# Down-weight low parts moved from GpSimd to VectorE, with loads, adds and normalising reordered

### What does this kernel compute?

```python
def conv_ffn(h, conv_hist, w_up, w_dw, b_dw, w_down):   # D = 1024, D_FF = 2816
    up = h @ w_up                                       # 1024 -> 5632
    ext = jnp.concatenate([conv_hist, up], axis=1)
    c = ext[:, 0:T] * w_dw[0] + ext[:, 1:T + 1] * w_dw[1] + ext[:, 2:T + 2] * w_dw[2] + b_dw
    a, b = jnp.split(c, 2, axis=-1)
    return (jax.nn.silu(a) * b) @ w_down, ext[:, -(CONV_W - 1):]

ffn, new_conv = conv_ffn(x1, conv_hist, w_up, w_dw, b_dw, w_down)
x2 = layer_norm(ALPHA * x1 + ffn + ple, ln2_g, ln2_b)
```

### What does the change do?

- The low parts of the down weights (`down_lows`, four a pair) are made by VectorE instead of GpSimd, at places of their own in VectorE's period; the fourth of a block's last pair comes ahead of `hidden_low`.
- In block 0 the adds of the down products are interleaved one by one with the lows of the weight sums, the first one ahead of the low of S2.
- At a block change the first two token loads are issued ahead of the third down load, the stores and loads of `y` are spread out, and each tile of `y` has a load semaphore of its own.
- The normalising of the block before is spread over three f (tiles 0; 1 and 2; 3; then 4; 5) instead of two.
- On ScalarE the high part of S4 comes after the first copy of the next f, and in f = 1, 2 of blocks 1 and 2 copy 1 comes ahead of `product_hi`.

```diff
@@ -2616,7 +2617,7 @@
                 r = (FIRST[b] + t) * P
                 if b > 0:
                     sp.wait_ge(st_y[t], 16 * b)
-                sp.dma_start(y[t], g["y0"][r:r + P, :]).then_inc(y_in, 16)
+                sp.dma_start(y[t], g["y0"][r:r + P, :]).then_inc(y_in[t], 16)
 
             def store_y(b, t):
                 r = (FIRST[b] + t) * P
@@ -2647,43 +2648,56 @@
 
             def even_loads(b, f, p, at_next, at_d, turning=False):
 
+                next_loads(b, f, p, 0, at_next, () if b == 0 else (A11, A22))
+                load_down(b, p, at_d, 0)
                 if turning:
                     load_y(b, 3)
-                    if BLOCKS[b] > 4:
-                        load_y(b, 4)
-                    for t in range(5, BLOCKS[b - 1]):
-                        store_y(b - 1, t)
-                    for t in range(5, BLOCKS[b]):
-                        load_y(b, t)
-                next_loads(b, f, p, 0, at_next, () if b == 0 else (A11, A22))
-                load_down(b, p, at_d, 0)
+                    store_y(b - 1, 4)
                 if b == 0:
                     store_sums(f + 1, (S3, S1, S2))
                     next_loads(b, f, p, 0, at_next, (A11, A22))
                     store_sums(f + 1, (S4,))
                 next_loads(b, f, p, 0, at_next, (A12,))
-                next_loads(b, f, p, 0, at_next, (S2, S1, S3))
+                if turning and BLOCKS[b] > 4:
+                    load_y(b, 4)
+                next_loads(b, f, p, 0, at_next, (S2,))
+                if turning:
+                    for t in range(5, BLOCKS[b - 1]):
+                        store_y(b - 1, t)
+                    for t in range(5, BLOCKS[b]):
+                        load_y(b, t)
+                next_loads(b, f, p, 0, at_next, (S1, S3))
                 load_down(b, p, at_d, 1)
                 next_loads(b, f, p, 0, at_next, (S4,))
 
             def odd_loads(b, f, p, at_next, at_d, turning=False):
 
-                turn = isinstance(f, int) and f == FT - 1
+                turn = isinstance(f, int) and f == FT - 1 and b < 2
+                if turn:
+                    load_x(b + 1, B11)
+                    load_x(b + 1, B21)
                 load_down(b, p, at_d, 2)
                 for j in range(PRODUCTS):
-                    if turn and b < 2:
+                    if turn and j > 1:
                         load_x(b + 1, j)
+                    if turning and b > 0 and j == 4:
+                        store_y(b - 1, 0)
                     next_loads(b, f, p, 1, at_next, ((A11, A22), (A12,), (), (), (S2, S1), (S3,), (S4,))[j])
-                    if j == 1 and b == 0 and not turn:
+                    if j == 1 and b == 0 and not (isinstance(f, int) and f == FT - 1):
                         store_sums(f + 1, SUMS)
                     if j == 1:
                         load_down(b, p, at_d, 3)
                     if turning and b == 0 and j > 0:
                         load_y(0, j - 1)
-                    if turning and b > 0 and 0 < j < 6:
-                        store_y(b - 1, j - 1)
-                        if j > 2:
-                            load_y(b, j - 3)
+                    if turning and b > 0 and j == 4:
+                        store_y(b - 1, 1)
+                        store_y(b - 1, 2)
+                        load_y(b, 0)
+                    if turning and b > 0 and j == 5:
+                        load_y(b, 1)
+                if turning and b > 0:
+                    store_y(b - 1, 3)
+                    load_y(b, 2)
 
             for j in (A11, A12, S1):
                 sp.sem_inc(raw_in[j], 16)
@@ -2720,7 +2734,6 @@
         @block.gpsimd
         def _(pool):
             pool.sem_inc(combined, 3 * 4)
-            pool.sem_inc(dlo, 4)
             pool.sem_inc(xlo_pool, 1)
             pool.memset(power[:, :], -0.5).then_inc(powered, 1)
             pool.wait_ge(powered, 1)
@@ -2760,12 +2773,6 @@
                     stored(S4)
                     pool.tensor_tensor(s4, a12, s2, ALU.subtract).then_inc(combined, 1)
 
-            def down_lows(b, p, parts):
-                for m in parts:
-                    pool.wait_ge(dhi, down_n(b, p, m))
-                    hi, lo = down_piece(b, p, m)
-                    pool.tensor_tensor(lo, d_raw[:, :], f32(hi), ALU.subtract).then_inc(dlo, 1)
-
             def tokens(b, roles):
                 w_ = BLOCKS[b] * TILE_X
                 for j in roles:
@@ -2791,50 +2798,22 @@
                     pool.wait_ge(centred, t + 1)
                     pool.tensor_tensor(y[t], y[t], ln_g[:, :], ALU.mult).then_inc(scaled, 1)
 
-            def even(b, f, p):
-
-                if b == 0:
-                    if not (isinstance(f, int) and f == 0):
-                        down_lows(0, p - 1, (3,))
-                        pool.wait_ge(prod, per_f(0, f, PRODUCTS, S1))
-                        combine(0, f + 1, p, 1)
-                    if not (isinstance(f, int) and f == FT - 2):
-                        combine(0, f + 2, p + 1, 0, (0, 1, 2))
-                    down_lows(0, p, (0,))
-                    if not (isinstance(f, int) and f == FT - 2):
-                        combine(0, f + 2, p + 1, 0, (3,))
-                else:
-                    if not (isinstance(f, int) and f == 0):
-                        down_lows(b, p - 1, (3,))
-                    weight_low(b, f + 1, S3)
-                    if not at_end(b, p):
-                        down_lows(b, p, (0,))
-                    weight_low(b, f + 1, S4)
-
-            def odd(b, f, p):
-
-                nb, nf = following(b, f, 1)
-                down_lows(b, p, (0, 1, 2) if at_end(b, p) else (1, 2))
-                if nb < 3:
-                    weight_low(nb, nf, S3)
-                    weight_low(nb, nf, S4)
+            def sums(f, p):
+
+                if not (isinstance(f, int) and f == 0):
+                    pool.wait_ge(prod, per_f(0, f, PRODUCTS, S1))
+                    combine(0, f + 1, p, 1)
+                if not (isinstance(f, int) and f == FT - 2):
+                    combine(0, f + 2, p + 1, 0)
 
             combine(0, 1, 0, 1)
             tokens(0, (T4,))
-            even(0, 0, 0)
-            odd(0, 1, 0)
-            for b in range(3):
-                if b > 0:
-                    down_lows(b - 1, LAST, (3,))
-                    root(b - 1, range(BLOCKS[b - 1]))
-                    even(b, 0, 0)
-                    odd(b, 1, 0)
-                with pool.Fori(0, LAST - 1) as q:
-                    even(b, 2 * q + 2, q + 1)
-                    odd(b, 2 * q + 3, q + 1)
-                even(b, FT - 2, LAST)
-                odd(b, FT - 1, LAST)
-            down_lows(2, LAST, (3,))
+            sums(0, 0)
+            with pool.Fori(0, LAST - 1) as q:
+                sums(2 * q + 2, q + 1)
+            sums(FT - 2, LAST)
+            for b in range(2):
+                root(b, range(BLOCKS[b]))
             for t in range(BLOCKS[2]):
                 offsets(2, (t,))
                 if t > 0:
@@ -2938,12 +2917,9 @@
 
             def finish_up(b, f, p, i, par):
 
-                nb, nf = following(b, f, 1)
                 begin(b, f, p, i, 0)
                 carry_out(b, f, p, i, 0)
                 copy(b, f, par, 3)
-                if nb < 3:
-                    weights(nb, nf, (S4,))
                 begin(b, f, p, i, 1)
                 carry_out(b, f, p, i, 1)
 
@@ -2979,8 +2955,11 @@
                 copy(b, f, i, 0)
                 carry_in(b, f, p, i, 0)
                 if before is not None:
+                    weights(b, f, (S4,))
                     weights(b, f, (A22,), p, i)
                     activate(*before[:4])
+                if begins and b > 0:
+                    down_highs(before[0], before[2], (3,))
                 if begins:
                     tokens(b, (T1,) if b else (T3,))
                 if at_end(b, p) and i == 1:
@@ -2988,22 +2967,26 @@
                 if more:
                     weights(nb, nf, (A11,))
                 carry_in(b, f, p, i, 1)
+                early = b > 0 and isinstance(f, int) and f in (1, 2)
+                if early:
+                    copy(b, f, i, 1)
                 if before is not None:
                     product_hi(*before[:4])
                 if begins and b > 0:
                     tokens(b, (T3,))
-                copy(b, f, i, 1)
+                if not early:
+                    copy(b, f, i, 1)
                 if i == 1:
                     down_highs(b, p, (1,))
-                elif before is not None:
+                elif before is not None and not begins:
                     down_highs(before[0], before[2], (3,))
                 if more:
                     weights(nb, nf, (A12,))
                 if begins:
                     tokens(b, (B22, T4))
+                copy(b, f, i, 2)
                 if x_next:
                     tokens(b + 1, (B11,))
-                copy(b, f, i, 2)
                 if more:
```

(69 more changed lines are left out.)

### Where does the old version spend its time?

How to read it: one execution, slowest core, us unless ns; L and a number is a source line. 1 busy time by engine, 2 the same in 40 slices (tenths; PEclk the granted TensorE clock), 3 DMA queues, 4 the chain that set the end, 5 groups by cost and what they waited for, 6 DMA issues and landing times. The chain is left out here.

```text
span 3043.4 us, 47351 instructions
## 1 busy us (share of the span) xinstructions
PE 2853.6 (94%) x14597; PEld 2481.4 (82%) x14597; DVE 2110.9 (69%) x3081; ACT 1451.0 (48%) x2947; POOL 1066.3 (35%) x816
## 2 busy tenths in 40 slices
PE   8998999999999899999899999988999997999996
PEld 6877787777777688887798988878999996888885
DVE  5635776777776444445687877797777778788776
ACT  4342555877787222222453444443544544455553
POOL 5341544766676433334433333210111111111113
PEclk9997998999999999999999999989999998999998
DMA  4226452222113333334633324344323334533331
GB/s 136 87 69 145 139 167 56 43 62 47 43 43 129 129 104 103 103 103 147 206 108 103 118 91 133 116 142 161 100 93 117 100 94 137 183 121 119 107 119 58
DMA packets 234859, 333.26 MB, mean 110 GB/s; under 512 B 66897, under 2 KB 109617, under 8 KB 233361
## 3 DMA queue, kind: packets, MB, share of 16 engines
q1 hardware_dynamic: 234736, 331.76, 35.5%
HBM read 246.05 MB, written 85.63 MB: 109 GB/s over the span
## 5 line engine op out<-in xcount | busy, mean ns | idle before, releaser
L3053 DVE TENSOR_TENSOR mx_w_lo<-ff_w_raw,mx_w_hi 128x512 fp32r<-128x512 f32 x390 | 312.3, 827 | 23.8 <-ACT mx_w_hi L2867 23.7
L2767 POOL TENSOR_TENSOR mx_odd<-ff_d_raw,mx_odd 128x512 fp32r<-128x512 f32 x66 | 91.5, 1386 | 596.1 <-ACT mx_odd L2876 595.4
L2867 ACT ACTIVATE mx_w_hi<-ff_w_raw 128x512 fp32r<-128x512 f32 x390 | 232.7, 622 | 33.9 <-POOL ff_w_raw L2755 33.9
L3110 DVE TENSOR_TENSOR ho_raw<-ho_raw,ff_d 128x512 f32<-128x512 f32 x264 | 168.3, 681 | 114.4 <-PE ff_d L86 110.0
L1567 POOL TENSOR_TENSOR at_p_lo<-at_p,at_p_hi 128x512 fp32r<-128x512 f32 (+2 forms) x160 | 187.6, 1173 | 164.1 <-ACT at_p_hi L1604 162.5
L2876 ACT ACTIVATE mx_odd<-ff_d_raw 128x512 fp32r<-128x512 f32 x66 | 41.5, 629 | 395.1 <-PE ff_d L86 389.7
L1597 ACT ACTIVATE at_p<-at_s 128x512 f32<-128x512 f32 (+1 forms) x320 | 169.9, 531 | 111.6 <-PE at_s L1793 56.4
L1709 DVE TENSOR_TENSOR at_p_lo<-at_p,at_p_hi 128x512 fp32r<-128x512 f32 (+1 forms) x160 | 187.3, 1171 | 45.2 <-ACT at_p_hi L1604 44.3
L84 PE MATMUL ff_d<-mx_odd,ff_h_hi 128*128 128x512 f32 x364 | 146.7, 403 | 40.5 <-DVE ho_raw L3110 30.2
L1604 ACT ACTIVATE at_p_hi<-at_p 128x512 fp32r<-128x512 f32 (+1 forms) x320 | 179.0, 560 | 0.0
L3086 DVE SCALAR_TENSOR_TENSOR ff_cv_a<-ff_up_a,ff_taps,ff_cv_a 128x768 f32<-128x768 f32 (+1 forms) x132 | 123.3, 934 | 55.5 <-ACT ff_cv_a L2933 28.2
(11 more groups left out here) (558 smaller groups left out, 9860.2 us busy)
## 6 DMA issues: line engine op xcount, KB each, us to landing
ff_w_raw<-in_w_ffn_p SPq DMA_DIRECT2D x216, 256.0 KB, 3.5
ff_w_raw<-scratch_sums SPq DMA_DIRECT2D x176, 256.0 KB, 3.5
ff_d_raw<-in_w_ffn_p SPq DMA_DIRECT2D x132, 256.0 KB, 2.8
scratch_sums<-ff_w_raw SPq DMA_DIRECT2D x84, 256.0 KB, 3.5
ho_raw<-in_x SPq DMA_DIRECT2D x17, 512.0 KB, 4.1
mx_m_raw<-scratch_mix_t SPq DMA_DIRECT2D x17, 512.0 KB, 5.2
scratch_x_t<-mx_work SPq DMA_DIRECT2D x17, 512.0 KB, 2.6
scratch_y<-mx_work SPq DMA_DIRECT2D x17, 512.0 KB, 2.9
```

What stands on the lines that cost most here:

```text
L2767: pool.tensor_tensor(lo, d_raw[:, :], f32(hi), ALU.subtract).then_inc(dlo, 1)
L2867: act.activation(w[j][0], raw, ACT.Copy).then_inc(whi, 1)
L3053: dve.tensor_tensor(w[j][1], raw, f32(w[j][0]), ALU.subtract).then_inc(wlo_dve, 1)
L3110: dve.tensor_tensor(y[t][:, H[i]], y[t][:, H[i]], ps_d[2 * (t % 2) + i][:, :], ALU.add)\
```

### How long did it take before?

| what | value |
|---|---|
| time, median of 3 runs | 3042.74 us (3041.82 to 3044.16) |
| profiled execution: time, span | 3045.18 us, 3043.4 us |
| TensorE busy | 2853.6 us, 94% |
| VectorE busy | 2110.9 us, 69% |
| ScalarE busy | 1451.0 us, 48% |
| GpSimd busy | 1066.3 us, 35% |
| mean granted TensorE clock | 0.97 of full speed |

### What was expected?

The prediction took TensorE to bound the feed-forward stage, so only its waits could be won. Its terms, -22 - 20 - 5 + 15 = -32 us, gave 3011 us, range 2988 to 3037.

### Faster or slower?

The edit cost 1.5% of the run time.

The kernel after takes 3089.65 us (median of 4 runs, 3084.96 to 3093.85) against 3043.42 us before: 1.0149 times the time, 95% interval 1.0133 to 1.0165. It is slower by 46 us. The profiled execution took 3089.1 us, its span is 3087.3 us.

What follows compares the result with a forecast made beforehand.

Steps and rivals of the forecast that it cites:

- the price of the lows on VectorE: Feed-forward stage: some 130 lows add 3.3 us a pair to VectorE, which still fits; 15 us charged for order.
- The term for the first adds: Block 0: adds ahead of sum lows spare TensorE one wait in each of ten pairs; 22 us off.
- The block changes: Two block changes: earlier token loads, earlier fourth down low and spread normalising win 20 of 55 us of TensorE idling.
- The later high part of S4: On ScalarE: its copies start 0.6 us sooner, against 23.0 us of TensorE waits for ff_first; 5 us off.
- The rival that the prediction named: On VectorE, 33 pairs each stall about 2 us at a late-loaded down low; 66 us, giving about 3062; slower 0.11.

### Why was the prediction wrong?

The main cause: the change put the low parts of the down weights into VectorE's in-order line at two places where they hold up other work. With one low moved ahead of two weight lows the kernel is 45 us faster, and with the third piece moved too it is another 25 us or so faster, the work being the same. The prediction said 3011 us and the kernel took 3089.65, against 3043.42 before.

- **The step that failed: the price of the lows on VectorE.** The prediction counted 3.3 us more busy time on VectorE a pair of hidden slices, judged that it fits, and charged 15 us for order. With the lows back on GpSimd and all else as changed the kernel took 3008.03 us, so they cost 82 us. The busy time was the wrong measure twice over. It hardly grew: with the lows on GpSimd VectorE is busy for 2098.3 us and with the lows on it for 2118.9, since its weight lows are slowed less by GpSimd. And it is not where the price lies: that is in what a low stands behind, and in what stands behind a low.
- **First place, about 45 us.** The fourth low of a pair is the last input of the down products, and it stood behind two weight lows that are needed later. In block 0 these three take 4.8 us together, as they run against GpSimd's sums; TensorE waits 3.4 us and then runs at the lower clock for some 3 us. In all the wait is 46.8 us in 27 times. With this one instruction moved ahead of the two the wait is 4.5 us and the time 3044.72 us. Some 31 of the 45 us come in block 0, where a pair takes 48.9 us instead of 52.4.
- **Second place, about 27 us by the ratios to the kernel before.** The third low stood ahead of the last join, and its load had not landed: VectorE stood about 1.5 us a time (41.8 us in 28 times), with the join behind it, on which convolution, gate and hidden low hang. With the third piece's low moved behind the join, and its high part moved later on ScalarE likewise, the time is 3019.27 us. ScalarE too had stood for this load, 65.0 us with only the fourth low moved and 34.3 with the third piece moved as well. So the place of the third piece is shown to cost this time; how it divides between VectorE's line and ScalarE's is not.
- **The term for the first adds (22 us off) was right.** With the lows on GpSimd the nine pairs of block 0 take 413.2 us against 436.2 before the change, 23 less. In that kernel, taking the add order back made it about 34 us slower (from 0.9882 to 0.9995 of the kernel before), with 24.0 us of waits for the first add in 400 us of block 0; the extra over 22 comes with some other part of the change that was not found. In the kernel as changed the gain did not show. A likely reason, not tested by itself, is that the down products started later for the low, so that there was less of a wait for the adds to save.
- **The block changes (20 us off) were nearly right.** They take 120.3 and 117.7 us against 130.6 and 124.3: 17 us. The kernel with the lows alone moved has 131.8 and 124.5, so it is not the place of the lows that gave this; which of the loads, the normalising and the earlier copies did was not taken apart.
- **The later high part of S4 (5 us off) had the wrong sign.** With it put back the kernel took 3075.53 us, 14 less. TensorE's waits for the first copy are 24.8 us with the move and 27.3 without, so it saves little there. It now stands beside A22's ahead of the silu, and VectorE's gate waits for the silu 20.1 us, a wait that is absent with S4 back. That this wait makes the 14 us is argued and not shown, and the move was tried only with the lows on VectorE.
- **The rival that the prediction named was close in kind.** It said that VectorE would stand at a down low whose load is late, and that a later product's inputs would follow late, at about 3062 us. That is the second place above, at 27 us and not the 66 it was priced at. It missed the first, where no load is late at all.

The same reading was to be had before the run: in the kernel before, GpSimd starts the fourth low at 1741.4 us, 0.7 us after ScalarE started its high part, ahead of sums that then keep it busy for 7 us, and VectorE's lows of A22 and A11 in that moment take 1.45 and 1.74 us. Behind them in VectorE's line, at 1.74 us as well, it would end at about 1746.6 us (an estimate from these durations) instead of 1742.7, and the down products began at 1743.7.

### What carries over to other kernels?

When work moves to another engine, price the place and not only the busy time: list what stands ahead of each moved instruction in the new line, with the durations that this stretch shows, and which wait it feeds; then what stands behind it, should its own input be late. In this kernel the instruction that completed the inputs of the bounding engine belonged ahead of what is needed later, and the one whose load came late behind what is needed now. Parts of a change that gain alone can be hidden by one that loses, so a change of several parts is measured in parts.

### What did the runs show of the hardware?

- A VectorE subtraction of 128x512 from SBUF operands takes 0.68 us alone and 1.74 us each while GpSimd runs one sum after the other; in a series the starts of the two engines alternated (1.75, 1.74, 1.76 us each against 1.50, 1.45, 1.47). Moving 132 lows, 100 us of work on VectorE, from GpSimd made VectorE's busy time only 14.9 us longer with nothing else changed (2110.9 to 2125.8), and 20.6 us in the company of the other changes (2098.3 to 2118.9).
- One wait of 3.39 us was followed by 3 us at a granted clock of 0.50. From 1500 to 1900 us the mean clock was 0.96 with seven waits of up to 3.4 us (23.8 us in all), and 1.00 with the low moved ahead, where the longest wait is 1.4 us.
